# First norm of a three-block network applied to results: x turned once, unscaled, in token halves, with the first weights in four pieces

**Profile.** The page is one execution under the profiler, slowest core; times in us unless marked ns, Lnnn a source line. Parts: engine busy times, 40 slices in busy tenths (PEclk is TensorE's granted clock), DMA queues, the critical chain, the costliest instruction groups (busy, mean ns, idle before and its releaser), DMA issues.

```text
span 1640.0 us, 23143 instructions
## 1 busy us (share of the span) xinstructions
PE 1614.0 (98%) x8429; PEld 1365.1 (83%) x8429; DVE 1054.2 (64%) x1641; ACT 665.4 (41%) x1164; POOL 1050.4 (64%) x793
## 2 busy tenths in 40 slices
PE   6999999999999999999999999999999999999998
PEld 5887887888888989999988888886878878877887
DVE  5323948774647745735747997999646886556614
ACT  5421247421324623523544456665313245555301
POOL 7676674567657784784765888787468653334664
PEclk9999999999999999999999999999999999999999
DMA  6333333322343242342334333222243322111231
GB/s 213 111 123 104 128 103 105 102 91 90 102 154 103 78 138 68 104 131 76 102 104 129 86 94 103 78 78 78 79 153 100 91 74 78 52 52 52 78 122 58
DMA packets 183225, 162.56 MB, mean 99 GB/s; under 512 B 7636, under 2 KB 174160, under 8 KB 182608
## 3 DMA queue, kind: packets, MB, share of 16 engines
q1 hardware_dynamic: 182920, 161.10, 31.4%
q10 hardware_dynamic: 200, 0.06, 0.0%
HBM read 155.87 MB, written 4.23 MB: 98 GB/s over the span
## 4 chain that ended last, share of the span: by engine, by line
PE 86%; DVE 9%; ACT 2%; POOL 1%; issue 1%; DMA 1%; DVEq 0%; SPq 0%; ACTq 0%; POOLq 0%
PE g_bank L1092 49%; PE g_bank L1509 10%; PE g_bank L1116 5%; PE g_bank L1141 3%; DVE t_bank L3298 2%; PE g_bank L1572 2%; PE t_bank L1509 2%; PE t_bank L1856 2%; PE g_bank L1726 1%; PE t_bank L1868 1%; PE t_bank L1452 1%; PE t_bank L1845 1%; DVE acc L2872 1%; PE t_bank L1657 1%; PE g_bank L1282 1%
## 5 line engine op out<-in xcount | busy, mean ns | idle before, releaser
L858 POOL TENSOR_TENSOR w_lo<-w_raw,w_hi 128x512 fp32r<-128x512 f32 x264 | 369.6, 1432 | 5.5
L841 POOL TENSOR_SCALAR w_hi<-w_raw 128x2048 fp32r<-128x2048 f32 x67 | 133.5, 1992 | 362.5 <-PE g_bank L1092 150.4
L1092 PE MATMUL g_bank<-x_hi,w_hi 128*128 128x512 f32 (+1 forms) x912 | 362.8, 398 | 0.6 <-DVEq L2742 0.2
L1092 PE MATMUL g_bank<-x_hi,w_lo 128*128 128x512 f32 (+1 forms) x912 | 353.7, 388 | 0.0
L1092 PE MATMUL g_bank<-x_lo,w_hi 128*128 128x512 f32 (+1 forms) x912 | 353.5, 388 | 0.0
L1092 PEld LDWEIGHTS g_bank<-x_hi,w_hi 128*128 128x128 f32 x912 | 171.3, 188 | 38.3 <-issue 4.8
L1092 PEld LDWEIGHTS g_bank<-x_hi,w_lo 128*128 128x128 f32 x912 | 171.2, 188 | 34.8
L1092 PEld LDWEIGHTS g_bank<-x_lo,w_hi 128*128 128x128 f32 x912 | 171.4, 188 | 33.9 <-issue 1.4
L3298 DVE SCALAR_TENSOR_TENSOR t_bank<-hc,cols,t_bank 128x512 f32<-128x512 f32 x280 | 187.0, 750 | 4.5 <-DVE hc L3282 2.7
L992 POOL TENSOR_TENSOR w_lo<-w_raw,w_hi 128x512 fp32r<-128x512 f32 x100 | 127.5, 1309 | 67.5 <-ACT w_hi L2389 67.5
L1092 PE MATMUL g_bank<-y_hi,w_hi 128*128 128x512 f32 x288 | 113.8, 395 | 0.0
(11 more groups left out here) (581 smaller groups left out, 3876.6 us busy)
## 6 DMA issues: line engine op xcount, KB each, us to landing
w_raw<-w_gate_up SPq DMA_DIRECT2D x44, 512.0 KB, 5.0
w_raw<-a_w_in SPq DMA_DIRECT2D x44, 512.0 KB, 4.4
w_raw<-b_w_in SPq DMA_DIRECT2D x38, 512.0 KB, 4.5
w_raw<-w_in SPq DMA_DIRECT2D x28, 512.0 KB, 4.6
w_raw<-w_kv SPq DMA_DIRECT2D x16, 512.0 KB, 4.3
w_raw<-w_out_mix SPq DMA_DIRECT2D x16, 512.0 KB, 6.6
w_raw<-w_down SPq DMA_DIRECT2D x16, 512.0 KB, 4.1
w_raw<-a_w_out SPq DMA_DIRECT2D x16, 512.0 KB, 4.4
```

Of the source, the lines that this page charges most:

```text
L841: nc.gpsimd.tensor_scalar(w_hi[:, par], w_raw[:, par], 1.0, 0.0, ALU.mult, ALU.add).then_inc(pool_chain, 1)
L858: last = nc.gpsimd.tensor_tensor(w_lo[:, par, s], w_raw[:, par, s], w_hi[:, par, s].bitcast(F32), ALU.subtract)
L1092: last = nc.tensor.matmul(g_bank[:, 2 * pair + f if banks is None else banks[f], 0:n], ww[:, k0 + k, ws], xk, start=(k == 0 and q == 0), s ...
```

**Starting point.**

| what | value |
|---|---|
| median of three runs | 1640.48 us |
| the profiled execution's own time | 1641.67 us |
| its span in the profile | 1640.0 us |
| PE busy | 1614.0 us (98%) |
| DVE busy | 1054.2 us (64%) |
| POOL busy | 1050.4 us (64%) |
| ACT busy | 665.4 us (41%) |
| chain that ended last, by engine | PE 86%, DVE 9%, ACT 2%, POOL 1%, DMA 1% |
| first of 40 slices: PE, DVE, ACT, POOL, DMA in tenths | 6, 5, 5, 7, 6 |

**Computes.**

```python
def rmsnorm(x, g):
    y = x * lax.rsqrt(jnp.mean(x * x, axis=-1, keepdims=True) + EPS)
    return y * g

# first block, x is (1, 512, 1024), mem is (1, 256, 1024)
u = rmsnorm(x, mix_norm)
proj = u @ w_in                                   # 1024 -> z 1024, xbc 1536, dt 16, v 1024
z, xbc, dt_raw, v = jnp.split(proj, ...)
xbc = silu(causal_depthwise_conv(xbc, conv_w, conv_b))
dt = softplus(dt_raw + dt_bias)
y = ssd_chunked(...) + d_skip * xs                # chunks of 128 tokens
y = rmsnorm(y * silu(z), ssd_norm)
h = x + concat(y, multi_scale_pool(v) * pool_scale) @ w_out
h = h + cross_attention(rmsnorm(h, xattn_norm), rmsnorm(mem, mem_norm), ...)
...
```

**Patch.** x is turned unscaled, once, in two halves of 256 tokens, straight from the loaded tiles; x_hi and x_lo are made of it with the norm's gain alone, and the residual copy hT is taken by VectorE from the same turned tiles. The norm's factor of a token is made meanwhile, by both VectorE and ScalarE, laid out over all partitions (r_row) by four small matmuls, and multiplies the results: r_row for xbc and v (one VectorE operation for each 128 by 512 result), the column rtok for z (in ScalarE's scale) and dt. Some matmuls of the identity with itself are put among the first turns (fill). The first job's weights come in four loads, two of them ahead of or around the last x tile, and the second job's rounded part moves from GpSimd to ScalarE. The memory's scaling moves from VectorE to ScalarE, and its turns to later steps of the second job. The diff, cut:

```diff
--- before.py
+++ after.py
-    [("params0", 1), ("xn", DT), ("params1", 2), ("mem1", 4), ("x", DT), ("xbcT", XS + GROUPS), ("dtT", 1), ("acs", 1), ("acsT", 1), ("cb", 2)]
+    [("gain", 1), ("xa", 4), ("xb", 2), ("params0", 1), ("x_root", 1), ("params1", 2), ("mem1", 4), ("xbcT", XS + GROUPS), ("dtT", 1), ("acs", 1), ("acsT", 1), ("cb", 2)]
...
+            def x_load(m):
+
                 sp.dma_start(x_nat[:, m, :], A["x"][0][m * P:(m + 1) * P, :]).then_inc(in_x[m], 16)
+
+            def first_weights(k0, k1, done):
+
+                sp.dma_start(w_raw[:, 0, k0:k1, :], w_cols("w_in", XBC0)(0)[:, k0:k1, :]).then_inc(done, 16)
+
+            for m in range(TT - 1):
+                x_load(m)
+            first_weights(0, 2, w_first[0])
+            x_load(TT - 1)
+            first_weights(2, 4, w_first[1])
+            first_weights(4, 6, w_loaded[0])
+            first_weights(6, 8, w_loaded[0])
...
-            for kind, i in FRONT[:2]:
-                front_load(kind, i)
+            front_load(*FRONT[1])
+            load_params(sp, 0, 1, in_small[0], behind=1)
...
-                pool.wait_ge(w_loaded[j % 2], 32 * (j // 2 + 1))
+                if j:
+                    pool.wait_ge(w_loaded[j % 2], 32 * (j // 2 + 1))
                 if kind == "xbc" and i >= 2:
                     pool.wait_ge(w_used, JOBS[f"xbc_{i - 2}"] + 1)
-                if j == KV_AT[0]:
-                    pool.wait_ge(t_ready, TASKS["xn"] + DT)
-                if j in KV_BY_ACT:
-                    pool.wait_ge(kv_rounded, KV_BY_ACT.index(j) + 1)
+                if j in HI_BY_ACT:
+                    pool.wait_ge(kv_rounded, HI_BY_ACT.index(j) + 1)
                 elif j:
                     front_hi(hi, raw_w)
...
+                        if q < 2:
+                            pool.wait_ge(w_first[q], 16)
+                        elif q == 2:
+                            pool.wait_ge(w_loaded[0], 32)
                         front_hi(hi[:, s], raw_w[:, s])
...
-            pe.wait_ge(const_ready, 1)
-            pe.wait_ge(in_small[0], 16 * len(PARAM_SETS[0]))
-            n = SET_ROWS[0]
-            nc.tensor.transpose(bank(TASKS["params0"])[:, 0:n], p_rows[0:n, 0, :], ident[0:n, 0:n]).then_inc(t_ready, 1)
-            pe.wait_ge(xn_ready, TT)
-
-            def xn_T(k):
-
-                b = bank(TASKS["xn"] + k)
+            def fill(n):
+
+                for _ in range(n):
+                    nc.tensor.matmul(g_bank[:, 0, 0:P], ident[:], ident[:], start=True, stop=True)
+
+            def x_T(b, m, k):
+
+                c = k % 2 * 2 * P + m % 2 * P
+                return nc.tensor.transpose(b[:, c:c + P], x_nat[:, m, k * P:(k + 1) * P], ident[:])
+
+            pe.wait_ge(pool_chain, 2)
+            fill(6)
+            pe.wait_ge(in_gain, 16)
+            nc.tensor.transpose(bank(TASKS["gain"])[:, 0:DT], p_rows[0:DT, 0, :], ident[0:DT, 0:DT]).then_inc(t_ready, 1)
+            first_half = [bank(TASKS["xa"] + i) for i in range(4)]
+            for m in range(2):
+                pe.wait_ge(in_x[m], 16)
+                for k in range(DT):
+                    last = x_T(first_half[k // 2], m, k)
+                    if m and k % 2:
+                        last.then_inc(t_ready, 1)
+            fill(4)
+            pe.wait_ge(in_x[2], 16)
+            for k in range(4):
+                x_T(g_bank[:, 2 + k // 2, :], 2, k)
+            fill(5)
+            pe.wait_ge(in_x[3], 16)
+            for k in range(4):
+                last = x_T(g_bank[:, 2 + k // 2, :], 3, k)
+                if k % 2:
+                    last.then_inc(xb_ready, 1)
+
+            def last_quarters(i):
+
+                b = bank(TASKS["xb"] + i)
+                for k in (4 + 2 * i, 5 + 2 * i):
+                    for m in (2, 3):
+                        last = x_T(b, m, k)
+                last.then_inc(t_ready, 1)
+
+            last_quarters(0)
+            fill(2)
+
...
+            def root_of_x():
+
+                pe.wait_ge(x_rstd, 1)
+                b = bank(TASKS["x_root"])
                 for m in range(TT):
-                    last = nc.tensor.transpose(b[:, m * P:(m + 1) * P], xn_nat[:, m, k * P:(k + 1) * P], ident[:])
+                    last = nc.tensor.matmul(b[:, m * P:(m + 1) * P], rtok[:, m:m + 1].to_broadcast([P, P]), ident[:],
+                                            start=True, stop=True)
                 last.then_inc(t_ready, 1)
-
-            for k in range(4):
-                xn_T(k)
...
-            def x_T(k):
-
-                if k == 0:
-                    for m in range(TT):
-                        pe.wait_ge(in_x[m], 16)
-                b = bank(TASKS["x"] + k)
-                for m in range(TT):
-                    last = nc.tensor.transpose(b[:, m * P:(m + 1) * P], x_nat[:, m, k * P:(k + 1) * P], ident[:])
-                last.then_inc(t_ready, 1)
...
-                if step == 0:
+                if step == 2:
                     params_1()
-                elif step <= 4:
-                    memory_T(step - 1)
-                elif 6 <= step < 6 + DT:
-                    x_T(step - 6)
-                elif step == 6 + DT:
+                elif 5 <= step < 9:
+                    memory_T(step - 5)
+                elif step == 14:
                     xbc_T(0)
...
-                        if k < DT - 4:
-                            xn_T(k + 4)
+                        if k == 0:
+                            last_quarters(1)
+                        elif k == 5:
+                            params_0()
+                        elif k == 6:
+                            pe.wait_ge(const_ready, 1)
+                            root_of_x()
...
-            act.wait_ge(const_ready, 1)
+            nc.scalar.dma_start(p_rows[0:DT, 0, :], A["mix_norm"].rearrange("a (r c) -> (a r) c", c=P)).then_inc(in_gain, 16)
+            act.wait_ge(pool_chain, 5)
...
-            def x_deviation(m):
-
-                act.wait_ge(x_squared, m + 1)
-                nc.scalar.activation(mstat[:, 12 + m:13 + m], mstat[:, 8 + m:9 + m], ACT.Sqrt, bias=eps[:, 0:1], scale=1.0 / D).then_inc(x_std, 1)
...
-            x_deviation(0)
-            x_deviation(1)
-            x_scaled(0)
-            x_deviation(2)
-            x_scaled(1)
-            x_deviation(3)
-            x_scaled(2)
-            i = TASKS["params0"]
-            link(copy(cols[:, 0:SET_ROWS[0]], ready(i)[:, 0:SET_ROWS[0]]))
+            i = TASKS["gain"]
+            link(copy(cols[:, 0:DT], ready(i)[:, 0:DT]))
             act.nop().then_inc(t_free[BANK[i]], 1)
             act.nop().then_inc(cols_ready, 1)
             for k in range(DT):
-                b = ready(TASKS["xn"] + k)
-                copy(x_hi[:, k, :], b, col["mix_norm"](k)).then_inc(nhi_ready, 1)
+                c = k % 2 * 2 * P
+                copy(x_hi[:, k, 0:2 * P], ready(TASKS["xa"] + k // 2)[:, c:c + 2 * P], col["mix_norm"](k)).then_inc(xa_hi, 1)
+            for k in range(DT):
+                c = k % 2 * 2 * P
+                if k < 4:
+                    act.wait_ge(xb_ready, k // 2 + 1)
+                    b = g_bank[:, 2 + k // 2, :]
+                else:
+                    b = ready(TASKS["xb"] + k // 2 - 2)
+                copy(x_hi[:, k, 2 * P:T], b[:, c:c + 2 * P], col["mix_norm"](k)).then_inc(nhi_ready, 1)
+            act.wait_ge(w_loaded[1], 32)
+            nc.scalar.activation(w_hi[:, 1], w_raw[:, 1], ACT.Copy).then_inc(kv_rounded, 1)
+            for m in (2, 3):
+                act.wait_ge(in_x[m], 16)
+                link(nc.scalar.activation(x_sq[:, 1, :], x_nat[:, m, :], ACT.Square, accum_out=mstat[:, 8 + m:9 + m]))
+            act.wait_ge(const_ready, 1)
+            act.wait_ge(x_squared, 2)
+            nc.scalar.activation(mstat[:, 12:16], mstat[:, 8:12], ACT.Sqrt, bias=eps[:, 0:1], scale=1.0 / D).then_inc(x_std, 1)
...
+            i = TASKS["x_root"]
+            link(copy(r_row[:], ready(i)))
+            act.nop().then_inc(t_free[BANK[i]], 1)
+            act.nop().then_inc(r_ready, 1)
+            act.wait_ge(x_rstd, 2)
+            for m in range(MT):
+                copy(mem1[:, m, :], mem1[:, m, :], mstat[:, 4 + m:5 + m]).then_inc(mem1_n, 1)
...
-                for k in range(DT):
-                    if k == 6:
-                        silu(1)
-                    i = TASKS["x"] + k
-                    b = ready(i)
-                    copy(hT[:, k, :], b).then_inc(h_tile, 1)
-                    act.wait_ge(h_tile, k + 1)
-                    act.nop().then_inc(t_free[BANK[i]], 1)
+                silu(1)
...
-                act.wait_ge(w_used, j + 1)
+                act.wait_ge(r_ready, 2 + j - JOBS["v"])
...
-                    nc.scalar.activation(zs[:, m, n * T:(n + 1) * T], g_bank[:, m, :], ACT.Silu).then_inc(zs_ready, 1)
+                    nc.scalar.activation(zs[:, m, n * T:(n + 1) * T], g_bank[:, m, :], ACT.Silu, scale=rtok[:, m:m + 1]).then_inc(zs_ready, 1)
...
-            def x_root(m):
-
```

(153 more changed lines are left out.)

18 lines of the change are left out of this document (5 added, 13 removed).

**Forecast.** TensorE, busy for 98% of the span, was taken to bound nearly everything. 1640.5 us less 10.2 (6.5 first job, about 3.7 second) plus 2 for multiplications and memory path gave about 1632 us, between 1627.5 and 1637.5.

**Outcome.** The edit cost 0.7% of the run time.

| | before | after |
|---|---|---|
| median, on the same chip | 1641.11 us (5 runs, 1640.41 to 1642.13) | 1652.12 us (5 runs, 1652.00 to 1653.96) |
| span of the profiled execution | 1640.0 us | 1650.8 us |
| PE busy | 1614.0 us | 1621.5 us |
| DVE busy | 1054.2 us | 1061.8 us |

The ratio after to before is 1.007, with an interval from 1.0059 to 1.0082: the change makes the kernel slower by 11 us, where 8.5 us less were forecast.

What follows compares the result with a forecast made beforehand.

Steps and rivals of the forecast that it cites:

- the front: At the start: first product at about 12.5 us, first job ending near 23.5 us instead of 30.1, 6.5 us gained.
- the 32 turns of the unscaled x: In the second job: these turns go, 4.8 us busy with overlap, in-stream about 3.7 us gained.
- the step that xbc's multiplications cost next to nothing: In xbc's jobs: multiplications by r_row, 0.7 us or more each on VectorE, fall where it is mostly idle.
- The forecast's term for the multiplications and the memory path: Whole kernel: 2 us taken off the gain for 20 multiplications by r_row on VectorE and for the memory path.
- the reading of the 180 to 220 us window: In v's stage: VectorE already busy 36.95 of 40 us, TensorE standing only about 1 us; cost kept within the 2 us.
- The forecast's strongest way to the other side: TensorE waits for all 5 to 8 us of v's multiplications; a late factor stalls the second job 4 us more: 1642 us.

**Why the change made the kernel slower, and why the prediction missed it.**

**Main cause.** The change gains a lead of 9.8 us at the start and loses all of it by 58 us, mostly because turns moved to later steps hold up VectorE's convolutions; between 155 and 224 us it loses 11.7 us more. That second loss comes mainly from multiplying v's results by the norm's factor on VectorE, in the stage where VectorE also makes the running sums of the pooling windows. With that multiplication alone added to the kernel before (by a row of ones), it took 1652.69 us instead of 1640.91. In the kernel after, leaving it out shortened the stage from 69.3 to 62.2 us (57.6 before the change). Those 7 us are more than the 5.2 us that the four pairs of multiplications take (1.3 us each). Each pair stands between a product and its copy into the window's buffer: ScalarE copies only behind it, and TensorE can't start the next product in that bank. So the third window starts 9.4 us later, ScalarE copies v's last results out at 204.4 instead of 195.1 us, and TensorE waits 2.2 and 6.0 us for v's banks, with about half the clock behind each wait.

**Right: the front.** The forecast had the first product at 12.5 us, the second job at 23.5 us, and 10.2 us gained with the 32 turns of the unscaled x gone. Measured: 11.83 us, 24.35 us, and 9.8 us up to the memory job, 0.4 us of it by a turn that only moved. The mechanism and the size held. The fill matmuls give 0.4 us of it: without them the second job started at 24.72 us.

**Wrong: the step that xbc's multiplications cost next to nothing, since VectorE is mostly idle there.** VectorE is busy for 64% of the whole span, but at 53.62 us in the kernel before it ended the convolution that frees a bank, and TensorE began the next product with that bank at 53.92 us. There was no slack, and a TensorE that runs 10 us ahead asks 10 us sooner. It then waited 2.3 us and 4.4 us and worked at about half clock for some 5 us. Multiplying xbc's results by ones in the kernel before costs 3.6 us. But most of the front's loss is order, not work: with the second xbc turn put back ahead of the memory job, the kernel after gained 5.1 us; with VectorE's convolution of the second tile also ahead of its work on the memory, 6.3 of the 9.8 us of lead were still there at 149 us; and leaving the multiplications of xbc out gained 0.3 us, within the spread of the runs. The forecast's term for the multiplications and the memory path, 2 us, was the one mis-sized: it measured about 9.8 us at the front and 11.7 us in v's stage, 21.5 in all.

**Wrong: the reading of the 180 to 220 us window.** The forecast saw that VectorE was busy for 36.95 of 40 us there, and that TensorE stood for about 1 us, and still put v's multiplications within its 2 us. The two figures together say that there was no room: where two engines are both full to the end of a stage, a delay of either delays the stage. In the kernel before the last window's sum left VectorE at 212.2 us, and TensorE finished z's first half at 212.7 us. The forecast's strongest way to the other side, that TensorE waits for all of v's multiplications (5 to 8 us) and 4 us at the front, came nearest, but ended at 1642 us; it gave the wait the length of the multiplications and left out the half clock, the copy put off behind them and the rest of the lost lead.

**What passes the lateness on.** That it is the engines' order of work, not the added work as such, was shown by mending it. With the front's turns put back, z's weights loaded earlier, two pairs of buffers for v and the last multiplication drawn forward, the waits for v's banks vanished, and one of 12.2 us appeared on z's banks, since ScalarE emptied them behind the rounding of the last window; that kernel took 1647.91 us. With the emptying put first as well, it took 1634.56 us, 6.4 us less than the kernel before, with all the multiplications in it. So the gain of 8.5 us that was forecast is near what the change is worth once the order fits; as it was written, the order did not fit.

**Not settled.** Without v's multiplications the stage still takes 4.6 us more than before: 3.0 us of them are a longer wait for v's last bank, the rest about half the clock behind it. What makes that bank late was only in part found (1.1 us are there when the first window starts, behind two more operations in the chain of dt). In the traces VectorE's operations with two inputs in SBUF take longer when GpSimd works: a sum of 128 by 512 takes 0.69 us or 1.67 us, and the change moves where the two meet. No run took that apart. Nor was the v stage's mend tried in the kernel before; it could gain at most little there, since TensorE's waits in it add up to 1.1 us.

**What to carry to other kernels.**

A busy share of 64% says nothing about slack: before work is put on an engine that is off the critical path, look at when it releases each buffer in that stage and when the bounding engine asks for it. A lead won upstream is kept only if every releaser downstream can be early too; otherwise it turns into waits, and here most waits cost clock on top (4.35 us of waiting lost another 2.5). When a wait is taken away and another comes up of the same size, follow the reader that frees the next buffer: its order of work may hold back a cheap release behind a late one.

**What the runs showed of the hardware.**

TensorE's clock was low after three of the four waits, and not in the same way. After 4.35 us of standing it was low from the first matmul on (0.43 us apart instead of 0.23, clock 0.52 from 50 to 55 us), and so it was after 5.98 us (until 210.4 us). After the wait of 2.31 us the memory job came at full rate, 0.12 us apart for 256 columns. In the run without v's multiplications a wait of 2.30 us at the same place was followed by matmuls 0.21 us apart for over 3 us, so by these rows the length of a wait alone does not tell what follows. After one of 2.18 us the rate was full at first and fell while TensorE worked, as the timeline of PE after, 192 to 197 us, shows:

```profile
192.77 0.39 PE L1161 MATMUL g_bank<-w_hi,x_lo 128*128 128x512 f32 x1
...
193.78 0.63 PE L1161 MATMUL g_bank<-w_hi,x_hi 128*128 128x512 f32 x1
...
196.77 0.49 PE L1161 MATMUL g_bank<-w_lo,x_hi 128*128 128x512 f32 x1
```

The two levels are 1.2 and 2.4 GHz. By these rows a wait can cost time beyond its own length: from 193.8 to 196.8 us seven matmuls took 3.0 us where 1.6 would do. The Trainium skill (TensorE: Matmul & The Clock Gate, Part 1: The HAM clock gate) tells of the same near halving of the matmuls' spacing between an engine just started and one at work; the traces agree.

VectorE's timeline in the kernel after, from 196 to 210 us, with GpSimd's beside it:

```profile
196.89 2.28 DVE L2989 TENSOR_TENSOR wbuf<-acc 128x512 f32<-128x512 f32 x1
199.21 1.65 DVE L2989 TENSOR_TENSOR acc<-wbuf 128x512 f32<-128x512 f32 x1
200.89 1.12 DVE L2992 TENSOR_TENSOR acc<-acc,inv_n 128x16 f32<-128x16 f32 x1
...
203.15 0.66 DVE L2994 SCALAR_TENSOR_TENSOR acc<-acc,raw 128x496 f32<-128x496 f32 x1
...
206.13 0.69 DVE L2989 TENSOR_TENSOR wbuf<-raw 128x512 f32<-128x512 f32 x1
```

```profile
196.51 2.13 POOL L858 TENSOR_SCALAR w_hi<-w_raw 128x2048 fp32r<-128x2048 f32 x1 [9.35 <-DMA w_raw<-w_in]
198.72 6.22 POOL L875 TENSOR_TENSOR w_lo<-w_raw,w_hi 128x512 fp32r<-128x512 f32 x4
```

While GpSimd splits weights (to 204.94 us) a VectorE sum of two SBUF operands takes 1.65 to 2.28 us instead of 0.69, and even an operation on 16 columns takes 1.12 us instead of 0.18. The Trainium skill (SBUF — State Buffer, Who interferes with whom) says that such an instruction contends with a GpSimd instruction that reads SBUF, and calls the ports that the two engines share an exclusive lock. The rows above agree, but not every such instruction is slowed: at 203.15 us, in the same stretch, one of 128 by 496 took its usual 0.66 us. All this is seen here, not tested.
